# Moving the state-space work inside the heads of an even layer's mixer: scans, B products, phasor products, one bank evacuation and the B setup

**Trace summary.** How to read it: one execution, slowest core, us unless ns; L and a number is a source line. 1 busy time by engine, 2 the same in 40 slices (tenths; PEclk the granted TensorE clock), 3 DMA queues, 4 the chain that set the end, 5 groups by cost and what they waited for, 6 DMA issues and landing times.

```text
span 2202.1 us, 47249 instructions
## 1 busy us (share of the span) xinstructions
PE 2154.3 (98%) x18442; PEld 2131.5 (97%) x18442; DVE 1474.7 (67%) x1799; ACT 1034.5 (47%) x1348; POOL 643.2 (29%) x604
## 2 busy tenths in 40 slices
PE   8899999999999999999999999999999999999997
PEld 8888889999999999999999999999999999999997
DVE  6678886777666555666666766676666555666665
ACT  5445554444444444444444445444444444544443
POOL 4555550124343002343311000124434003343311
PEclk9999999999999999999999999999999999999998
DMA  6444334455554555555456433455554556454553
GB/s 265 144 154 151 143 138 175 175 192 195 196 197 172 185 195 218 191 193 188 170 197 234 140 120 140 177 184 202 190 190 171 193 194 220 178 209 177 177 198 117
DMA packets 64604, 398.71 MB, mean 181 GB/s; under 512 B 7168, under 2 KB 9728, under 8 KB 29056
## 3 DMA queue, kind: packets, MB, share of 16 engines
q1 hardware_dynamic: 60192, 391.15, 49.6%
q10 hardware_dynamic: 4320, 6.27, 0.8%
HBM read 395.29 MB, written 2.10 MB: 180 GB/s over the span
## 4 chain that ended last, share of the span: by engine, by line
PE 88%; issue 5%; DVE 2%; POOL 1%; ACT 1%; DVEq 1%; POOLq 0%; DMA 0%; ACTq 0%; SPq 0%
PE PS L1535 26%; PE PS L1536 26%; PE PS L1539 26%; PE PS L1695 1%; PE PS L1697 1%; PE PS L1696 1%; DVE lo L769 1%; PE PS L1530 1%; PE PS L1531 1%; PE PS L1532 1%; ACT hi L370 1%; PE PS L1904 0%; PE PS L1903 0%; PE PS L1919 0%; DVEq L984 0%
## 5 line engine op out<-in xcount | busy, mean ns | idle before, releaser
L769 DVE TENSOR_TENSOR lo<-raw,hi 128x1024 fp32r<-128x1024 f32 (+2 forms) x826 | 950.4, 1169 | 520.5 <-ACT hi L370 515.4
L370 ACT ACTIVATE hi<-raw 128x1024 fp32r<-128x1024 f32 (+2 forms) x826 | 786.4, 969 | 768.3 <-PE PS L1539 693.2
L1535 PE MATMUL PS<-XS,hi 128*128 128x256 f32 x3584 | 843.7, 278 | 8.4 <-ACT hi L370 8.4
L1536 PE MATMUL PS<-XS,hi 128*128 128x256 f32 x3584 | 838.6, 277 | 0.0
L1535 PEld LDWEIGHTS PS<-XS,hi 128*128 128x128 f32 x3584 | 674.2, 188 | 11.8 <-issue 10.4
L1536 PEld LDWEIGHTS PS<-XS,hi 128*128 128x128 f32 x3584 | 674.3, 188 | 0.4
L1539 PE MATMUL PS<-XS,lo 128*128 128x256 f32 x3584 | 480.6, 276 | 0.0
L1539 PEld LDWEIGHTS PS<-XS,lo 128*128 128x128 f32 x3584 | 440.9, 188 | 0.0
L1535 PE MATMUL PS<-YF,hi 128*128 128x256 f32 x1408 | 331.8, 276 | 0.0
L1536 PE MATMUL PS<-YF,hi 128*128 128x256 f32 x1408 | 331.8, 276 | 0.0
L1492 POOL TENSOR_TENSOR ctmp<-apad,cws 128x512 f32<-128x512 f32 x88 | 132.0, 1521 | 526.4 <-DVE apad L818 526.4
(11 more groups left out here) (265 smaller groups left out, 2367.2 us busy)
## 6 DMA issues: line engine op xcount, KB each, us to landing
raw<-in_ffn_up SPq DMA_DIRECT2D x176, 1024.0 KB, 4.8
raw<-in_ffn_dn SPq DMA_DIRECT2D x128, 704.0 KB, 4.1
raw<-in_w_in SPq DMA_DIRECT2D x51, 1024.0 KB, 4.8
raw<-in_w_oe SPq DMA_DIRECT2D x16, 1024.0 KB, 4.8
raw<-in_w_oo SPq DMA_DIRECT2D x16, 1024.0 KB, 4.8
raw<-in_mla_dn SPq DMA_DIRECT2D x9, 1024.0 KB, 4.8
raw<-in_w_ukv SPq DMA_DIRECT2D x8, 1024.0 KB, 4.8
raw<-in_w_uq SPq DMA_DIRECT2D x8, 768.0 KB, 4.3
```

Source lines behind the costliest of these rows:

```text
L370: act.activation(hi[:, p % SLOTS, 0:n], raw[:, u % SLOTS, off:off + n], ACT.Copy).then_inc(hi_ready, 1)
L769: V.tensor_tensor(lo[:, p % SLOTS, 0:n], raw[:, u % SLOTS, off:off + n], f(hi[:, p % SLOTS, 0:n]), ALU.subtract).then_inc(lo_ready, 1)
L1535: mm(PS[:, bank, 0:T], wh, x[:, 0:T], start=first, stop=False)
L1536: mm(PS[:, bank, 0:T], wh, x[:, T:2 * T], start=False, stop=False)
```

**Timings so far.**

| | before |
|---|---|
| median of 3 runs | 2202.09 us (2200.86 to 2205.36) |
| the profiled execution's own time | 2204.26 us |
| its span | 2202.1 us |
| TensorE busy (PE) | 2154.3 us, 98% |
| VectorE busy (DVE) | 1474.7 us, 67% |
| ScalarE busy (ACT) | 1034.5 us, 47% |
| GpSimd busy (POOL) | 643.2 us, 29% |
| granted TensorE clock, mean | 0.989 |

**Task.**

```python
proj = hn @ w_in                      # 2048 -> 512 (u) + 4 x 1536 (q, k, v, g)
# S5 part, 32 groups of 16 channels, 64 complex states each:
bu = einsum(u, bb)                    # B product, complex
x  = associative_scan(a, bu)          # x[t] = a x[t-1] + bu[t], complex a
y  = gelu(Re(C x) + d * u); y = y * sigmoid(y @ glu_w + glu_b)
# retention part, 6 heads of 256, chunks of 128 tokens:
inner = (q k^T) * dmask;  o = inner v + (q xi) r;  o = rms(o) * ret_norm * silu(g)
h = h + concat(y, o) @ w_out
```

**Modification.**

- `scan(0)` moves from behind the split of the fourth V piece to behind the second, `scan(1)` from behind the next head's fourth K piece to behind its second.
- `b_u(0)` moves from behind the fourth K piece to behind the second; `c_x(0)` (behind the third V piece) and `b_u(2)` (behind the fourth) both move behind the second V piece. `bu_copy` moves from the fourth to the second piece of its step.
- The phasor products of half 1 move from the G pieces to the V pieces, those of half 0 from the Q pieces to the K pieces at the end of the head before (except for the first chunk).
- The second V bank is evacuated by ScalarE instead of VectorE, and the semaphore `v_ready` goes.
- `s5_b` of head 0 moves from behind the fourth Q piece to behind the second V piece.
- The loop has two turns (heads 2 and 3), and head 4 is unrolled, on TensorE, VectorE and ScalarE.

```diff
 # ScalarE
-                def phasor_products(k, j):
-                    n, m0 = 32 << j, 4 * (h0 - 1) + 2 * k
-                    if j == 0 and k == 0 and h0 == 1:
+                def phasor_products(b, k, j):
+                    n, m0 = 32 << j, 4 * b + 2 * k
+                    if b + k + j == 0:
                         act.wait_ge(near_ready, 1)
                     else:
-                        act.wait_ge(comb_done, S_(3 * k + j, 6))
+                        act.wait_ge(comb_done, at(6 * b + 3 * k + j, 6, r))
...
-                    if s5 and i < 3:
-                        phasor_products(0, i)
+                    if s5 and i == 1:
+                        bu_copy(0)
+                        bu_copy(1)
                     if s5 and i == 2:
                         load_c()
-                    if s5 and i == 3:
-                        bu_copy(0)
-                        bu_copy(1)
+                    if h0 == 1 and i < 3:
+                        phasor_products(0, 0, i)
...
-                splits(p0 + 8, 16, r)
+                for i in range(4):
+                    split(p0 + 8 + i, 16, r)
+                    if s5 and i > 0:
+                        phasor_products(h0 - 1, 1, i - 1)
                 for i in range(4):
                     split(p0 + 12 + i, 16, r)
-                    if s5 and i < 3:
-                        phasor_products(1, i)
-                    if s5 and i == 3:
+                    if s5 and i == 1:
                         bu_copy(2)
                         bu_copy(3)
...
-                act.activation(Vr[:, 0, :], PS[:, pair(e0 + 2), 0:T], ACT.Copy, scale=rtok[:, 0:1]).then_inc(v_ready, 1)
+                act.activation(Vr[:, 0, :], PS[:, pair(e0 + 2), 0:T], ACT.Copy, scale=rtok[:, 0:1])
+                act.activation(Vr[:, 1, :], PS[:, pair(e0 + 2) + 1, 0:T], ACT.Copy, scale=rtok[:, 1:2]).then_inc(bank_free, 1)
...
+                    if 0 < h0 < 4 and i > 0:
+                        phasor_products(h0, 0, i - 1)
...
-            with act.Fori(0, 3) as r:
+            with act.Fori(0, 2) as r:
                 even_head(r, 2, True)
+            even_head(None, 4, True)
 # VectorE
                     split(p0 + 4 + i, 16, r)
-                    if h0 == 0:
-                        (s5_angles, s5_phasor, s5_factor, s5_b)[i]()
+                    if h0 == 0 and i < 3:
+                        (s5_angles, s5_phasor, s5_factor)[i]()
...
                     split(p0 + 8 + i, 16, r)
-                    if s5 and i == 3:
+                    if h0 == 0 and i == 1:
+                        s5_b()
+                    if s5 and i == 1:
                         scan(0)
...
-                dve.wait_ge(v_ready, H_(1, 1))
-                V.tensor_scalar(Vr[:, 1, :], PS[:, pair(e0 + 2) + 1, 0:T], rtok[:, 1:2], None, ALU.mult).then_inc(bank_free, 1)
...
                     split(p0 + 16 + i, 16, r)
-                    if s5 and i == 3:
+                    if s5 and i == 1:
                         scan(1)
 # TensorE
                 def after_k(i):
...
-                    if s5 and i == 3:
+                    if s5 and i == 1:
                         b_u(0)
...
-                    if s5 and i == 2:
+                    if s5 and i == 1:
                         c_x(0)
-                    if s5 and i == 3:
                         b_u(2)
...
-                        pe.wait_ge(v_ready, H_(1, 1))
```

More of the change, by code:

```diff
@@ L283, in build @@
         kq_ready = sem("kq_ready")
-        v_ready = sem("v_ready")
         s_done = sem("s_done")
@@ L1092, in _ @@
             even_head(None, 1, True)
-            with dve.Fori(0, 3) as r:
+            with dve.Fori(0, 2) as r:
                 even_head(r, 2, True)
+            even_head(None, 4, True)
             even_head(None, 5, False, True)
@@ L1742, in _ @@
             even_head(None, 1, True)
-            with pe.Fori(0, 3) as r:
+            with pe.Fori(0, 2) as r:
                 even_head(r, 2, True)
+            even_head(None, 4, True)
             even_head(None, 5, False, True)
```

**Predicted.** TensorE was taken to set the time, standing still in heads 0 to 4 where VectorE is late; of 35 us of waits and slow clock 11 stay and 24 go: 2202 - 24 = 2178 us, between 2168 and 2193.

**Effect.** About level: a run takes 0.24% less time than it did.

The changed kernel takes 2198.20 us (median of 12 runs, 2194.21 to 2200.41) against 2202.55 us for the kernel before in the same runs: ratio 0.9976, 95% interval 0.9966 to 0.9986. It is faster by 4.3 us between the medians, 0.24% by the ratio, where 24 us were forecast.

What follows compares the result with a forecast made beforehand.

Steps and rivals of the forecast that it cites:

- the 35 us of the forecast: Heads 0 to 4, TensorE: the most the change can win, from waits for VectorE and the slow clock around them.
- about 11 were to stay: Heads 0 to 4: of the 35 us of waits and slow clock about 11 stay and 24 go.
- The wait at the first V piece: TensorE waits there five times for `lo`, 20.0 us in all; 4 to 5 us a head should shrink to about one.
- A remainder of about one microsecond a head: TensorE before its C product: two V pieces, about 5.6 us, cover 6.15 us of `scan(0)` placed behind V2.
- falls partly elsewhere: GpSimd's rotation, which stretches VectorE's instructions, partly moves away as B products and phasors come earlier; no size of its own.
- Some 12 us of slow clock around five stops, all of it to be won: Heads 0 to 4: granted clock falls to 0.81 around a stop, costing about 2.5 us; five stops some 12 us more.
- Head 0: The B setup moves in the same way as the scan, with 2 to 3 us of wait left in head 0.
- The way to the other side: VectorE still late at V1; TensorE stands some 3 us at C product and V3, clock falls again: 2208 us; slower 0.07.

**Why the prediction was right in direction and wrong in size.**

The forecast was 2178 us, a win of 24 us out of about 35 that stops and slow clock in heads 0 to 4 were said to cost. The kernel took 2198.2 us, ratio 0.9976 (0.9966 to 0.9986): a win of 4.3 us.

**The main cause.** In heads 1 to 4 VectorE is late while GpSimd rotates the B product beside it, and the change moved the place at which TensorE waits for VectorE: in heads 2 to 4 from the first V piece to the C products behind the second, while head 1 kept the wait at its C products. These four waits, 11.8 us in all, and the half clock behind them cost nearly as much as the old ones. Between 45 and 395 us idle time and missing clock took 23.0 and 12.5 us before, which is the 35 us of the forecast, and 15.5 and 16.2 us after, where about 11 were to stay. With GpSimd's four rotation operations left out of the changed kernel, and all else in its place, it took 2175.25 us, 20 us less; the four stops shrank to one of 0.8 us, and the granted clock was 1.00 in every 10 us of that stretch.

**The wait at the first V piece: right, and more than forecast.** The second scan of a chunk, moved behind the second K piece, fills VectorE's idle time, and together with the move of the B setup (`s5_b`) the wait at the V pieces falls from 20.0 to 3.6 us. The move of this scan alone, in the kernel before, won 0.32%, 7 us.

**"A remainder of about one microsecond a head" behind `scan(0)`: this step failed.** It set 6.15 us of scan against 5.6 us of two V pieces, as if the scan began with the first product. In head 2 it began 1.25 us later (178.25 against 177.0 us) and took 7.3 us; its two multiplications took 1.55 and 1.75 us, of which 1.2 us each is their time alone, beside GpSimd's phasor operations from 180.57 to 183.16 us. The two V pieces took 5.9 us. That leaves 1.25 + 7.3 - 5.9 = 2.6 us; the C products waited 2.84 us in that head and 2.7 to 3.4 us in all four, 11.8 us, where about 4 were forecast.

**GpSimd's rotation "falls partly elsewhere": this step failed.** It fell on the same chain, the one from the gate's multiplication (`Gr`) to the split of the first V piece. VectorE took 19.9 us for it in the changed kernel, 19.2 before, and 15.4 without the rotation. Before, the first rotation of head 2 began 12 us behind the gate (162.87 us) and ran into the V splits:

```profile
175.29 2.41 POOL L1448 TENSOR_TENSOR S<-S,E 128x1024 f32<-128x1024 f32 x1
...
181.85 1.44 POOL L1452 TENSOR_TENSOR S<-S 128x512 f32<-128x512 f32 x1
```

In the changed kernel it began 7 us behind the gate (155.85 us) and lay whole within the chain:

```profile
163.25 2.40 POOL L1452 TENSOR_TENSOR S<-S,E 128x1024 f32<-128x1024 f32 x1
165.61 2.84 POOL L1453 TENSOR_TENSOR S<-S,E 128x1024 f32<-128x1024 f32 x1
168.59 2.10 POOL L1455 TENSOR_TENSOR S<-S 128x512 f32<-128x512 f32 x1
```

Between 45 and 395 us GpSimd's busy time rose from 150 to 161.5 us with the same 158 instructions. And two `lo` splits of VectorE at the same time, each 1.22 us when it runs alone:

```profile
166.12 3.42 DVE L773 TENSOR_TENSOR lo<-raw,hi 128x1024 fp32r<-128x1024 f32 x1
...
169.46 2.32 DVE L773 TENSOR_TENSOR lo<-raw,hi 128x1024 fp32r<-128x1024 f32 x1
```

The first split ends 1.1 us after the GpSimd operation that ran when it started (165.61 + 2.84 = 168.45 us), the second 1.1 us after the next one (170.69 us): in these rows they take turns, whole instruction by whole instruction. The Trainium skill, "SBUF — State Buffer", section "Who interferes with whom", describes this as an exclusive lock on a pair of ports that the two engines share. The ends of these rows, 1.1 us behind each GpSimd operation, agree.

**Some 12 us of slow clock around five stops, all of it to be won: this step failed, and it is the largest miss.** The size was right, 12.5 us before, but 16.2 us stood there after. The clock still fell in the four heads with a stop: in head 2 it was 0.52 for 7.0 us behind a stop of 2.84 us, against 0.51 for 5.6 us behind one of 4.84 us before. A shorter stop did not buy a shorter slow stretch: five stops before cost 2.5 us of clock each on the mean, four after 4.1 us. So 7.5 us less idle time became a start of the out projection 4.4 us earlier.

**Head 0: right.** With the B setup behind the second V piece two waits of about 1 us stand there instead of one of 5.6 us, and the clock does not fall. The forecast left 2 to 3 us there. Moved alone, the setup won 0.44% (0.28 to 0.61), some 10 us, which is more than that wait and its slow products; in that trace the clock also stayed up behind a stop of 2.67 us in head 1, and where the rest comes from is open. The whole change won 0.24% (0.14 to 0.34), so the remaining moves show no net win in heads 1 to 4; with them the out projection starts 4.0 us later in the traces.

**The way to the other side** that the forecast named has the mechanism of the outcome: TensorE stood at the C products for some 3 us with a new fall of the clock. The forecast tied this to a first V piece that is still late, which came only in head 1, with 1.6 us, and left it out of its sum.

**Other places helped in part.** With the scan and the C and B products moved on behind the fourth V piece the kernel took 2192.46 us, some 6 us less than the change: stops came back at the attention product (5.0 us) and at the early B product (4.4 us), where VectorE was late again. With the C and B products alone moved there, it took 2211.58 us, because the scan then held back the `lo` of the third V piece. The kernel before with only the B setup and the second scan moved took 2191.74 us, ratio 0.9955 (0.9938 to 0.9972), with the rotation as it was. So the places have a share in the loss beside the rotation. How much each of the other moves (first scan, phasor products, early B products, the V bank on ScalarE, the unrolled head) bears was not tried one by one.

**What to carry to other kernels.**

When a wait is taken away, follow the waiting engine to its next wait on the same partner, with the partner's measured time beside its neighbours, before the gain is booked. An engine that works through a stage almost without a pause, with instructions stretched by a neighbour, is a second bottleneck: reordering mostly moved its stops here, with some 0.5% won by the best order tried, while less work beside it removed them and won 0.9% more than the change. Price a stop with the slow stretch behind it, and do not book that stretch as won while a stop stays. Try the parts of a change one by one: here one of them alone, the B setup, won 0.44% (0.28 to 0.61) and all together 0.24% (0.14 to 0.34).

**What the runs showed of the hardware that was not expected.**

- Stops near 2.5 us can go either way. Behind a stop of 2.67 us at the C product, in the kernel with the B setup alone, the granted clock stayed at 1.00; behind one of 2.71 us in head 4 of the changed kernel 18 V products in a row started 0.21 us apart. With the B setup and `scan(1)` moved together a stop of 2.37 us was followed by 16 such products.
- The narrow products suffer too: eight C products took 1.76 us and eight B products 2.08 us behind the stop of 2.84 us in the changed kernel, and 1.06 and 1.13 us where they stood behind the fourth V piece with no stop ahead.
- In the changed kernel one subtraction of 128x1024 on VectorE took up to 3.42 us beside GpSimd's rotation and 1.22 us alone, and GpSimd's 128x512 operations there took 1.3 us at the shortest and 2.1 to 2.3 us for the most part.

The stop of 2.67 us, in a window of the kernel with the B setup alone:

```profile
127.00:135.00 8.00, 7.78 (x60) 6.56 (x61) 7.81 (x11) 3.22 (x6) 2.96 (x4) 1.00 0.17 57
```
